# Expert weights cast to bf16 in DRAM during the mixer, with a new attention core, a weight ring and reordered recurrence and norms, in a four-layer diffusion backbone

### What is the reference?

```python
def _trunk_layer(x, cond, l, p, lb, ctx):
    sh1, sc1, g1, sh2, sc2, g2 = _adaln(cond, p['w_ada'][l], p['b_ada'][l])
    mix, new_ctx = _token_mix(x * (1.0 + sc1) + sh1, l, p, lb, ctx)
    x = _layer_norm(DN_ALPHA * x + g1 * mix, p['ln1_g'][l], p['ln1_b'][l])
    ffn = _moe(x * (1.0 + sc2) + sh2, l, p)
    x = _layer_norm(DN_ALPHA * x + g2 * ffn, p['ln2_g'][l], p['ln2_b'][l])
    return x, new_ctx

# _token_mix: one projection u @ w_in (1024 x 8192), then
#   A: w = softmax(q1 k1) - lam * softmax(q2 k2); out = w @ v       (4 heads, 1280 keys)
    s = jnp.einsum('bqhmd,bkhmd->bhmqk', qb, k).astype(F32) * scale
    a = jax.nn.softmax(s, axis=-1)
    w = a[:, :, 0] - lam * a[:, :, 1]
    return jnp.einsum('bhqk,bkhe->bqhe', w.astype(v.dtype), v)
#   B: depthwise conv and a gated linear recurrence (rglru), both directions
#   C: HGRN2, 4 heads with a 128x128 state, both directions (hgrn)
#   then each branch projected to 1024, gated, summed, and @ w_out

def _moe(u, l, p):                               # 32 experts, top 4 of each token
    logits = (t @ p['router_w'][l] + p['router_b'][l]).astype(F32)
    top_v, top_i = lax.top_k(logits, TOP_K)
    h = jnp.einsum('td,edf->tef', t, p['w1'][l]) + p['b1'][l]          # w1: 1024 x 2048 f32 per expert
    glu = jnp.minimum(h[..., ::2], 7.0); lin = jnp.clip(h[..., 1::2], -7.0, 7.0)
    act = glu * jax.nn.sigmoid(1.702 * glu) * (lin + 1.0)
    y = jnp.einsum('tef,te,efd->td', act, gate, p['w2'][l]) + gate @ p['b2'][l]   # w2: 1024 x 1024 f32
```

### What does the change do?

Eleven experts (11, 13, ..., 31) of each layer are cast from f32 to bf16, DRAM to DRAM, during that layer's mixer: six pieces per expert, 66 per layer, each 1 MB as written, issued on the GpSimd queue by a running count of assumed microseconds (`pace`) and held back until TensorE has come to a point some calls earlier. In the expert loop each load becomes two issues, one from the f32 weights and one from the bf16 copies, of which at most one is carried out. The columns of w_in and w_out come through a ring of three buffers with a fixed order of 18 blocks, each loaded when the block three before it is done; block 0 of the next layer is loaded at the end of the expert loop. Attention puts queries on the partitions for its output: 129 columns per matmul, of which the last is a column of ones in V and gives the denominator. The projections of the next hgrn head run between the steps of the recurrence of this one. The output projection runs by token halves, so that the first norm's first half follows its first half; the combine does likewise. The bias tables are made during attention, the adaLN sums of the next layer are shared between VectorE and GpSimd, the router computes its logits with experts on the partitions, and `X` is tracked by halves.

```diff
...
+CAST0 = 11
+PIECE_US = 13.2
...
+    WB1 = nc.dram_tensor("wb1", [32, 1024, 2048], BF16, kind="Internal").ap()
+    WB2 = nc.dram_tensor("wb2", [32, 1024, 1024], BF16, kind="Internal").ap()
...
+    ctok = {}
+    pc = dict(l=0, i=0, t=0.0, toks=[None, None, None])
+    pieces = [(e, j) for e in range(CAST0, 32, 2) for j in range(6)]
+
+    def cast_piece():
+        e, j = pieces[pc["i"]]
+        l = pc["l"]
+        if j < 4:
+            o, i_ = WB1[e, j * 256:(j + 1) * 256, :], w1_d[l, e, j * 256:(j + 1) * 256, :]
+        else:
+            o, i_ = WB2[e, (j - 4) * 512:(j - 3) * 512, :], w2_d[l, e, (j - 4) * 512:(j - 3) * 512, :]
+        ctok[(e, j)] = S.dma_raw("pool", lambda g: g.dma_start(out=o, in_=i_), extra=[pc["toks"][0]], group="cast")
+        pc["i"] += 1
+
+    def pace(us):
+        pc["t"] += us
+        while pc["i"] < len(pieces) and pc["i"] * PIECE_US < pc["t"]:
+            cast_piece()
+        pc["toks"] = pc["toks"][1:] + [S.tok("pe")]
...
-    wq_rr = [0]
-
-    def load_w_cols(wbufs, src_rows_ap, c0, ncols):
-        wb = wbufs[wq_rr[0] % len(wbufs)]
-        wq_rr[0] += 1
-        S.dma("pool", wb[:, :, 0:ncols], src_rows_ap.rearrange("(kc p) c -> p kc c", p=128)[:, :, c0:c0 + ncols])
-        return wb
+    wring3 = [wperm, None, None]
+    wpos = [0]
+
+    def wparts(l, k):
+        src = w_in_d[l].rearrange("(kc p) c -> p kc c", p=128)
+        if k < 6:
+            return [(0, 512, src[:, :, c0:c0 + 512]) for c0 in (C_Q, C_K, C_V, C_RX, C_RG, C_HI)[k:k + 1]]
+        if k < 10:
+            pr, half = (k - 6) // 2, (k - 6) % 2
+            return [(i * 256, 256, src[:, :, c0 + pr * 256:c0 + (pr + 1) * 256]) for i, c0 in enumerate(((C_HQ, C_HG), (C_HZF, C_HZB))[half])]
+        if k < 16:
+            c0 = C_MG + (k - 10) * 512
+            return [(0, 512, src[:, :, c0:c0 + 512])]
+        return [(0, 512, w_out_d[l].rearrange("(kc p) c -> p kc c", p=128)[:, :, (k - 16) * 512:(k - 15) * 512])]
+
+    def wissue(l, k):
+        wb = wring3[k % 3]
+        for o, n, src in wparts(l, k):
+            S.dma_raw("pool", lambda e: e.dma_start(out=wb.t[:, :, o:o + n], in_=src), [], [wb[:, :, :]], group="pre")
+
+    def wnext():
+        k = wpos[0]
+        return wring3[k % 3]
+
+    def wdone(l):
+        k = wpos[0]
+        if k + 3 < 18:
+            wissue(l, k + 3)
+        wpos[0] = (k + 1) % 18
...
+        def phase1(h):
+            kb = 6 + 2 * (h // 2)
             n_ = 0
-            for k, dst, fn in ((0, qh, AF.Silu), (1, ga, AF.Silu), (2, sg, AF.Sigmoid), (3, sg, AF.Sigmoid)):
-                for i in range(2):
-                    o = dst[i] if k < 2 else sg[i * 2 + k - 2]
-                    for th in range(2):
-                        bank = ps[4 + n_ % 3]
-                        n_ += 1
-                        proj_fm(wz[k // 2][k % 2], i, th, bank[:])
-                        S.act(o[:, th * 512:(th + 1) * 512], bank[:], fn)
-            if pr == 0:
-                load_pair(1)
+            for k, dst, fn in ((0, qh[h % 2], AF.Silu), (1, ga[h % 2], AF.Silu), (2, sg[(2 * h) % 4], AF.Sigmoid), (3, sg[(2 * h + 1) % 4], AF.Sigmoid)):
+                for th in range(2):
+                    proj_fm(wring3[(kb + k // 2) % 3], 2 * (k % 2) + h % 2, th, ps[2 + th][:])
+                for th in range(2):
+                    S.act(dst[:, th * 512:(th + 1) * 512], ps[2 + th][:], fn)
+                if h % 2 == 1 and k % 2 == 1:
+                    wdone(l)
+                yield
...
             if u % 2 == 0 and u < 6:
-                mask_hi(u // 2 + 1)
-            if u == 3:
-                for _ in chain(u):
+                mask_hi(h + 1)
+                p1 = phase1(h + 1)
+                for b, _ in enumerate(chain(u)):
+                    pace(5.0)
+                    if b < 4:
+                        next(nx, None)
+                        next(nx, None)
+                    else:
+                        next(p1, None)
+                for _ in p1:
                     pass
-                outh(1)
-                phase1(1)
-                for _ in prep(4):
-                    pass
-                continue
-            nx = prep(u + 1) if u + 1 < 8 else iter(())
-            for b, _ in enumerate(chain(u)):
-                next(nx, None)
+            else:
+                for b, _ in enumerate(chain(u)):
+                    pace(5.0)
+                    next(nx, None)
             for _ in nx:
                 pass
             if u % 2 == 1:
-                outh(u // 2)
+                outh(h)
 
...
+            wring3[1] = sb(EM, "wcol1", [128, 8, 512], BF16)
+            wring3[2] = sb(EM, "wcol2", [128, 8, 512], BF16)
+            for k in range(0 if l == 0 else 1, 3):
+                wissue(l, k)
...
+                    V = [sb(EA, f"v{t}", [128, 4 * 132], BF16) for t in range(10)]
...
+                    nxt = ada(EA, l + 1, 16, 4, split=True) if l + 1 < L else iter(())
+                    bpr = bias_prep(EA, l)
                     for which, c0, DST in (((0, C_Q, Q), (1, C_K, K)) if "noA1" not in stages else ()):
-                        wb = load_w_cols(wbufs, w_in_d[l], c0, 512)
+                        wb = wnext()
                         for h in range(4):
...
                                 proj_fm(wb, h, th, ps[th][:])
+                                pace(3.3)
...
-                            def emit_score(idx):
-                                m, kb = items[idx]
-                                k_ = pi + idx
...
-                                S.mm(ps[2 * m][:], V[kb][:, h * 128:(h + 1) * 128], p_[:], start=(kb == 0), stop=(kb == 9), signal=True)
-                                S.mm(ps[2 * m + 1][:], onesb[:], p_[:], start=(kb == 0), stop=(kb == 9), signal=True)
-                            pi += len(items)
-                            S.op("dve", lambda: nc.vector.reciprocal(out=rcp.t[:], in_=ps[1].t[:]), [ps[1][:]], [rcp[:]])
-                            S.tt(o_a[:], ps[0][:], rcp[:], ALU.mult)
-                            S.op("dve", lambda: nc.vector.reciprocal(out=rcp.t[:], in_=ps[3].t[:]), [ps[3][:]], [rcp[:]])
-                            S.tt(o_b[:], ps[2][:], rcp[:], ALU.mult)
-                            S.stt(o_a[:], o_b[:], lam_neg[:, l:l + 1], o_a[:], ALU.mult, ALU.add)
-                            S.act(sqa[:], o_a[:], AF.Square)
-                            S.mm(ps[1][:], ones[:], sqa[:])
-                            S.act(rcp[:], ps[1][:], AF.Ln, scale=1.0 / 128, bias=EPS)
-                            S.act(rcp[:], rcp[:], AF.Exp, scale=-0.5)
-                            S.tt(o_a[:], o_a[:], rcp[:], ALU.mult)
...
+                    def score(u, kb):
+                        h, qh, m = units[u]
+                        bank = ps[2 + sc_n[0] % 4]
+                        sc_n[0] += 1
+                        S.mm(bank[:], K[h][m][:, kb * 128:(kb + 1) * 128], Q[h][m][:, qh * 512:(qh + 1) * 512])
+                        S.act(pT[u % 2][kb][:], bank[:], AF.Exp, scale=0.125)
+
+                    def pv(u, k):
+                        h, qh, m = units[u]
+                        t, kb = k // 10, k % 10
+                        bank = ps[og[0] % 2]
+                        S.mm(bank[:, 0:129], pT[u % 2][kb][:, t * 128:(t + 1) * 128], V[kb][:, h * 132:h * 132 + 129], start=(kb == 0), stop=(kb == 9))
+                        if kb < 9:
+                            return
+                        og[0] += 1
+                        r = rc1[og[0] % 4]
+                        o = oa[(u // 2) % 2][t]
+                        S.op("dve", lambda: nc.vector.reciprocal(out=r.t[:], in_=bank.t[:, 128:129]), [bank[:]], [r[:]])
+                        if m == 0:
+                            S.ts(o[:], bank[:, 0:128], r[:], ALU.mult)
+                        else:
+                            S.tt(r[:], r[:], lam_neg[:, l:l + 1], ALU.mult)
+                            S.stt(o[:], bank[:, 0:128], r[:], o[:], ALU.mult, ALU.add)
+                            q_ = ssq[(u // 2) % 2]
+                            S.act(sqv[t % 2][:], o[:], AF.Square, accum_out=q_[:, t:t + 1])
...
+                    for u in range(17):
+                        for kb in range(10):
+                            if u < 16:
+                                score(u, kb)
+                            if u > 0:
+                                for k in range(4):
+                                    pv(u - 1, kb * 4 + k)
+                            if kb == 4 and u > 1 and u % 2 == 1:
+                                tail(u - 2)
+                            if kb % 3 == 1:
+                                next(nxt, None)
+                                pace(2.4)
+                        if u % 2 == 0:
+                            next(bpr, None)
+                    tail(15)
...
-                wbr = sb(ED, "wbr", [128, 12, 1024], BF16)
-                S.dma("pool", wbr[:], w_br_d[l].rearrange("n (kc p) c -> p (n kc) c", p=128))
```

(157 more changed lines are left out.)

286 lines of the change are left out of this document (149 added, 137 removed).

### What did one profiled run look like?

One profiled execution on the slowest core, in us unless ns is written; L12 is line 12 of the kernel. 1 busy time (PEld: TensorE's weight loads), 2 busy tenths in 40 slices (PEclk: granted clock), 3 DMA queues, 4 the chain that ended last, 5 costly groups with the idle time before them and its releaser, 6 DMA issues.

```text
span 11725.8 us, 110959 instructions; the slowest of 8 cores (11437.3 to 11725.8 us)
## 1 busy us (share of the span) xinstructions
PE 6942.2 (59%) x29660; PEld 2937.8 (25%) x29660; DVE 4075.1 (35%) x6535; ACT 2512.9 (21%) x3931; POOL 974.7 (8%) x1181
## 2 busy tenths in 40 slices
PE   2734756777473476677646346667565446466655
PEld 1211322223221132222212123223222123222222
DVE  4435321222544442122254444222235344322224
ACT  0333111111143311111114431111112532111111
POOL 0011010000101101000010111000010020100001
PEclk8765767777676576677877667778777767688877
DMA  6320289998232138999843114999971012699995
GB/s 176 107 29 18 47 167 181 169 181 167 83 107 30 26 51 162 172 166 172 165 104 110 23 28 87 171 176 172 181 177 38 9 26 43 126 171 175 175 180 137
DMA packets 543636, 1374.22 MB, mean 117 GB/s; under 512 B 32224, under 2 KB 148832, under 8 KB 540768
## 3 DMA queue, kind: packets, MB, share of 16 engines
q0 software_dynamic: 401872, 1004.91, 50.1%
q1 hardware_dynamic: 141200, 362.21, 9.1%
HBM read 3619.88 MB, written 211.62 MB: 327 GB/s over the span
## 4 chain that ended last, share of the span: by engine, by line
PE 37%; DMA 34%; DVE 14%; issue 7%; ACT 4%; POOL 1%; POOLq 1%; SPq 1%; DVEq 0%; another core or an unknown queue 0%; ACTq 0%
PE ps L162 35%; DMA wslot<-w1d 29%; DVE ssall L200 3%; DMA wcol<-w_in 2%; DVE x L187 1%; DVE bc L211 1%; ACT pT L181 1%; DVE acc L200 1%; DVE rcp L836 1%; DVE ii L211 1%; DMA wslot<-w 1%; PE ps L166 1%; DMA wst<-w_ada 1%; DVE x L197 1%; DVE xr L200 1%
## 5 line engine op out<-in xcount | busy, mean ns | idle before, releaser
L162 PE MATMUL ps<-wslot,xT 128*128 x8064 | 2219.1, 438 | 1653.2 <-DMA wslot<-w1d 1653.2
L162 PEld LDWEIGHTS ps<-wslot,xT 128*128 128x128 bf16 x8064 | 846.2, 109 | 3001.8 <-issue 2582.6
L197 DVE TENSOR_SCALAR gc<-ps 128x512 bf16<-128x512 f32 x504 | 348.7, 692 | 3476.5 <-PE ps L162 3470.8
L162 PE MATMUL ps<-u,wcol 128*128 128x512 bf16 x3584 | 924.3, 414 | 425.9 <-DMA wcol<-w_in 409.6
L181 ACT ACTIVATE sgm<-gc 128x512 bf16<-128x512 bf16 x504 | 317.2, 629 | 3943.3 <-DVE gc L197 3943.2
L162 PE MATMUL ps<-wslot,aT 128*128 x4032 | 1022.6, 412 | 0.0
L162 PEld LDWEIGHTS ps<-u,wcol 128*128 128x128 bf16 x3584 | 373.9, 105 | 930.0 <-issue 677.6
L162 PEld LDWEIGHTS ps<-wslot,aT 128*128 128x128 bf16 x4032 | 397.8, 104 | 608.7 <-issue 364.1
L205 DVE COPY aT<-psb 128x1024 bf16<-128x1024 bf16 x252 | 174.4, 692 | 912.5 <-PE psb L166 912.5
L204 ACT COPY yb<-ps 128x512 f32<-128x512 f32 x504 | 295.0, 585 | 766.4 <-PE ps L162 728.2
L1097 POOL DMA_DIRECT2D wslot<-w1d x244 | 110.7, 454 | 4125.0 <-DMA wslot<-w1d 1576.8
(11 more groups left out here) (261 smaller groups left out, 8456.6 us busy)
## 6 DMA issues: line engine op xcount, KB each, us to landing
wslot<-w1d POOLq DMA_DIRECT2D x252, 4096.0 KB
wslot<-w POOLq DMA_DIRECT2D x252, 2048.0 KB
ys<-yb SPq DMA_DIRECT2D x252, 512.0 KB, 9.4
wst<-w_ada SPq DMA_DIRECT2D x96, 768.0 KB, 5.5
xb<-xs SPq DMA_DIRECT2D x252, 256.0 KB, 13.1
wcol<-w_in POOLq DMA_DIRECT2D x48, 1024.0 KB
wst<-w_ada SPq DMA_DIRECT2D x16, 1536.0 KB, 11.0
wcol<-w_in POOLq DMA_DIRECT2D x32, 512.0 KB
```

The lines of the kernel that those rows point to most:

```text
L162: return self.op("pe", lambda: self.nc.tensor.matmul(_ap(out), lhsT=_ap(lhsT), rhs=_ap(rhs), start=start, stop=stop, **kw), [lhsT, rhs] + ...
L197: return self.op(eng, lambda: self._veng(eng).tensor_scalar(out=_ap(out), in0=_ap(in0), scalar1=_ap(s1), scalar2=_ap(s2), op0=op0, **kw), ...
```

### How fast was the old version?

| quantity | value |
|---|---|
| time, median of 3 runs | 11844.11 us (11754.65 to 11879.36) |
| profiled execution, its own time | 11727.07 us |
| span of the slowest core (core 0) | 11725.8 us |
| spans of the other cores | 11437.3 to 11715.6 us |
| TensorE matmul busy (29660 instructions) | 6942.2 us, 59% |
| VectorE / ScalarE / GpSimd busy | 4075.1 / 2512.9 / 974.7 us |
| moved by DMA | 1374.22 MB, mean 117 GB/s |
| chain that ended last | PE 37%, DMA 34%, DVE 14% |

### What happened to the run time?

New time over old: 0.912, so faster.

The changed kernel takes 10793.93 us (median of 4 runs, 10776.08 to 10982.43) against 11861.74 us before (median of 4, 11754.65 to 11892.76). The ratio is 0.912, with a 95% interval of 0.900 to 0.925: faster. The forecast was 10050 us with a range of 9550 to 10650, so the direction was right, the size too large, and the measured time 144 us above the range.

A forecast was written before the change was run, and what follows sets the result against it. The prediction took weight loads to bound the expert loop. Savings of 190 us there and 265 in the mixer, times 4, gave 1820 us off 11844, about 10025, stated as 10050 us, range 9550 to 10650.

The forecast's parts named there:

- the term for the mixer: Mixer of each layer: its own edits save some 285 us, less about 20 for casts in the way, 265 net.
- Loads of cast experts cost half: Expert loop: a cast load costs 37 us of all engines, an already cast expert 18.5; eleven save 204 us per layer.
- The loop follows its transfers: Expert loop: about 1130 us of DMA against 974 us of TensorE plus gaps, so 1190 us from 1380, 190 saved.
- The attention core: Attention core in the mixer: matmuls against ones and large reciprocals go, 253 to about 185 us.
- Twenty microseconds for casts in the way: Mixer: 407 us of casts per layer fit in idle transfer time, costing only about 20 us.
- Interleaving the hgrn projections: Hgrn in the mixer, 377 us with TensorE busy 175 and VectorE 178: interleaved projections save about 70 us.
- Front, merge and dispatch: Rest of the mixer: 60 us saved on weight-block waits, 45 on norms and combine, 40 on dispatch without bias tables.
- The strongest way to the other side: Mixer: pieces hold up GpSimd's queue, all 407 us return uncovered, own gains lost; about 12710 us; slower by over 1% 0.025.

### Why was the prediction right in direction and wrong in size?

The main cause of the measured gain is the expert loop, whose weight loads bound it. Its four passes fell from 5534 to 4863 us on core 4, 671 of the 695.6 us that this core gained in the two profiled executions. The prediction had 760 for them. In the pass of layer 1 the part ahead of the first cast expert took 413 us before and 420 after, and the part behind it 980 and 802, so the gain is that of the bf16 copies.

The step that failed is the term for the mixer. The prediction had it shorter by 265 us in each of four layers (285 from its own edits, less 20 for casts in the way), and on core 4 it changed by +18, -25 and -70 us, with +61 us in the stretch before the first loop. Even in layer 3, which has no adaLN sums, 195 us of the 265 are missing. By parts, there: the attention core gained 97 us where 68 were forecast; rglru and recurrence together lost 8 where 70 were to be gained; the front stage and merge to dispatch together lost 19 where 145 were to be gained (60 for weight waits, 45 for norms and combine, 40 for dispatch). No kernel besides these two was measured, so why these parts did not come is read from waits and not isolated by a run. In place of the gain the traces show engines that wait for small transfers (the k and v stores, cached keys and state loads: 109.3 us in the mixer of layer 1 against 16.0 before; state stores in the recurrence: 20.6 us against none) and adaLN sums that cost more than before; the reason why the small transfers take longer stays open.

**Loads of cast experts cost half: right.** The prediction priced an expert loaded from f32 at 37 us of all DMA engines and one already in bf16 at 18.5. In the loop of layer 1 the casting queue moved 188.75 MB in 83.0% of 1393 us before, 163 GB/s, which is 38.6 us for an expert of 6.3 MB; afterwards 189.80 MB in 78.0% of 1222 us. If 19.2 experts' bytes still go at 163 GB/s (740 us), the eleven others are left with 213 us, 19.4 us each. That is an estimate of 211 us of transfer time saved; the prediction said 204.

**The loop follows its transfers: nearly.** The forecast was 1190 us from 1380, 190 saved; on core 4 the loop of layer 1 went from 1393 to 1222 us, 171 saved, and on core 0, where it took 1431 us and not 1380, to 1250, 181 saved. TensorE's waits for f32 w1 fell from 470.6 us in 30 waits to 302.7 in 19, so an f32 expert still cost 16 us of waiting, and nine waits for bf16 copies made 20.7 us together. The prediction's 1130 us of transfers that the loop would still need do not follow from its numbers (92% of 1380, less 204, is 1066); measured are 90% of 1222, 1100 us. Of 211 us of transfer time 171 came out as time. That two slots leave no place for the time that an early bf16 expert frees beyond the next load, and that more slots would bring the rest, is only argued.

**The attention core: better than forecast where it was alone, and that was overlooked.** The prediction had 253 to 185 us for dropping the matmuls against ones and the wide reciprocals (on core 0; core 4 took 226). In layer 3, where no adaLN sums run, the core went from 208 to 111 us at a granted clock of 0.95. In layer 1 it went only from 226 to 199, at 0.72. Layer 1 thus took 18 us more than layer 3 in the old core and 88 more in the new, and in the front stage 27 more (339 against 312, where before it was 278 and 279). The prediction left this out: it priced the new form of the adaLN sums (the scale and shift values of the next layer), 128 loads of 192 KB in four buffers and shared with GpSimd, at nothing. VectorE waited 102.8 us for these loads in the mixer of layer 1 and GpSimd 131.1, where VectorE alone had waited 9.1. On VectorE these sums stand between the small reciprocals and scalings that free TensorE's banks: at 3155.14 us one ran after 1.28 us of waiting for its load, and the next reciprocal only behind it. In the core of layer 1 TensorE waited 65.7 us for reciprocals and scalings, in that of layer 3 14.9. In the same core VectorE waited 33.6 us for GpSimd's part of the bias tables, which were moved there; in layer 3, where GpSimd has no sums, 5.6 us. Over the whole mixer, layer 1 took 20 us more than layer 3 before and 108 after; layer 2 took 17 and 62 more. So the sums cost some 45 to 90 us more per layer than before, if the casts, which run in every layer, weigh the same in all; no run took the sums away alone. Whether it is the smaller loads, the crowded DMA or the arithmetic on GpSimd (1.34 us for one product of 128x384) is open.

**Twenty microseconds for casts in the way: too small.** The prediction took 407 us of casts as work that fits in idle transfer time. It fits by share: the DMA of layer 1's mixer went from 0.29 to 0.62 and did not fill up. But what the mixer waited for were single small transfers. State stores of 64 KB took 9.8 us instead of 1.5, and ScalarE, TensorE and VectorE waited for the k and v stores, the cached keys and the state loads together 109.3 us (28.2 + 29.2 + 20.8 + 31.1) against 16.0 for stores and keys and no listed wait for state before. In the recurrence VectorE waited 40 us for stores and loads of state in layer 3 (31.1 + 8.9) and 51.7 us in layer 1 (20.6 + 31.1), and none before; the stage grew by 44 and 55 us. Where the stage has no other change, in the direction of layer 3 that carries no projections in either kernel, these waits are the whole of the growth: it took 48.7 us instead of 25.7, and 23.4 us of it VectorE stood waiting for stores of state. Two edits bear on them together: the casts, and the state ring that went from 8 buffers to 5, so that each store is needed back sooner. The smaller ring alone would hardly do it: by an estimate from the 25.7 us that the eight steps of a direction took, a buffer of five is needed back after some 16 us, and a store landed in 1.5. The three buffers fewer take away some 10 us of the room that the longer landings then needed. How much of the waiting each brought is open. The longer landings are measured and coincide with the cast pieces (15.7 us to land a piece); whether they would shorten without the casts was not tried. The Trainium skill, "DMA: Bandwidth & Descriptors", section "Queues, rings and completion order", says that each DMA engine goes round the queues that have work, a whole packet at a time. That agrees with a store on another queue that takes 9.8 instead of 1.5 us while pieces are in flight, though no run here took the pieces away.

**Interleaving the hgrn projections: about 70 us forecast, little seen.** Rglru with the first projections did fall, 272 to 239 us. But the recurrence, into which the others moved, took 318 and 307 us where it took 263 with one block of projections exposed between two heads. The 29.2 us wait of VectorE at that block is gone, while in layer 3 the three directions that now carry projections took 37, 49 and 40 us instead of 26, 30 and 26. Some of this is the stores just named, since the direction without projections grew too; the rest would fit projections that stand in front of a recurrence step in TensorE's queue, at a granted clock of 0.59. How it divides is open.

**Front, merge and dispatch: less than forecast.** Of the 105 us for weight waits, norms and combine the front stage kept nothing even in layer 3 (279 to 312 us). In layer 1 the weight block no longer keeps TensorE waiting for 56.8 us, but the small rotary permutation keeps it for 24.6. This is the order of issue and not the transfer: GpSimd issued two weight blocks at 2901 us, sixteen small mask loads one by one from 2909 to 2928, and the permutation at 2929; TensorE used it at 2933. TensorE also waited 36.8 us for ScalarE's copies of q, k and v (15.3 before), some of which stood waiting for the k and v stores named above, and 20.8 us for the cached keys (4.3 before). In the merge of layer 3 it still waited 26.7 us for weight blocks (30.5 before), which the ring of three was to hide. Merge to dispatch gained 38 us in layer 1 and 14 in layer 3 of a forecast that gave 40 to the dispatch alone. At its end TensorE still waits 47.8 us for the scattered token rows to come back (41.1 before), which the prediction, seeing no engine busy, had not separated from the bias tables.

**The strongest way to the other side** was that the casts would come back uncovered in full, 407 us in each mixer. They did not: with all 66 pieces in it, the mixer of layer 3 was 70 us shorter than before and the one of layer 1 only 18 us longer.

### What carries over to other kernels?

Bytes moved from a stage that transfers bound to one with idle DMA are not free there: look for the small transfers that an engine waits for (here 64 KB stores, 1.5 us before and 9.8 after), and price their latency, not the share. Before spreading background work over a stage, see what each piece waits for on the engine that it is put on and what stands behind it there. A layer in which one of the parts is absent, or the part of a loop that comes ahead of the change, is a comparison that the trace already holds. And check that a stretch taken for a stage is all of it, by its count of instructions.

### What did the runs show of the hardware that was not expected?

The HBM read count rose from 3619.88 to 5698.16 MB, by 2078 MB. The casts of one core read 554 MB (44 experts of 12.6 MB) and the loads that they replace read 277 MB less, so 277 MB more were to be expected for one core; written bytes rose by 276.8 MB, as expected. The rest of the reads is not explained by anything in the two traces.

The same kernel's attention core ran at a granted clock of 0.95 in layer 3 and 0.72 in layer 1, where TensorE was busy for 90.81 of 111 us and for 120.27 of 199 us: the stage with more waits also had the lower clock between them. That the waits brought the clock down fits these rows; no run tested it.
